# Softmax attention of a two-layer encoder step: 512-key head pairs processed in rounds with 128-key pairs, 384-key with 256-key, the sample's last

### What does this kernel compute?

```python
logits = jnp.einsum('bthd,btkd->bhtk', q, k_sel) * ATT_SCALE
bias = rel_bias[t5_bucket(sel_pos - q_pos[None, :, None])]
logits = logits + jnp.moveaxis(bias, 3, 1)
logits = jnp.where(valid[:, None], logits, -jnp.inf)
p = jax.nn.softmax(logits, axis=-1)
return jnp.einsum('bhtk,btkd->bthd', p, v_sel)
```

### What was edited?

The pairs get an order of their own, `B_PAIRS`: 512 keys and 128 keys in turn, four times; then 384 and 256 in turn; then the sample's four pairs. Every function finds tile and pair there. Since two tiles now alternate, each has its own columns of the mask buffers (`MASK_AT`), so that a kept far mask is not overwritten. `yb_out` handles two pairs of different tiles, so it is two copies instead of one. The number of matmuls, exponents, bias additions and mask copies stays as it was; so do QA's groups, which go with the position of a pair and not with its tile.

```diff
+B_PAIRS = ([(t, m) for m in range(PAIRS) for t in (0, 4)] + [(t, m) for m in range(PAIRS) for t in (1, 2)]
+           + [(3, m) for m in range(PAIRS)])
+
+MASK_AT = {0: 0, 4: 384, 1: 0, 2: 256, 3: 0}
...
                 def logits(p):
-                    ti, m = divmod(p, PAIRS)
+                    ti, m = B_PAIRS[p]
...
                 def transpose_probs(s):
-                    ti, h = divmod(s, NH)
+                    ti = B_PAIRS[s // 2][0]
...
                     v.tensor_tensor_reduce(out=prob[0:n, c, 0:nk], in0=ps[0:n, s % 4, 0:nk],
-                                           in1=mask_bias[0:n, s % 2, 0:nk], scale=1.0, scalar=-TAKEN,
+                                           in1=mask_bias[0:n, s % 2, MASK_AT[ti]:MASK_AT[ti] + nk], scale=1.0, scalar=-TAKEN,
...
                 def yb_out(r):
-                    ti, m = divmod(2 * r, PAIRS)
-                    _, t0, n, _, _, _, _ = tile_of(*BT_ORDER[ti])
                     dve.wait_ge(s_pv, L * NBP + 2 * r + 2)
-                    v.tensor_copy(qy[:, m:m + 2, t0:t0 + n],
-                                  ps[:, 6, 0:256].rearrange("p (a n) -> p a n", a=2)[:, :, 0:n]).then_inc(s_yb, 1)
+                    for p in (2 * r, 2 * r + 1):
+                        ti, m = B_PAIRS[p]
+                        _, t0, n, _, _, _, _ = tile_of(*BT_ORDER[ti])
+                        last = v.tensor_copy(qy[:, m, t0:t0 + n], ps[:, 6, 128 * (p % 2):128 * (p % 2) + n])
+                    last.then_inc(s_yb, 1)
...
                 def masked_bias(s):
-                    ti, h = divmod(s, NH)
+                    ti, m = B_PAIRS[s // 2]
+                    h = 2 * m + s % 2
...
-                    pool.wait_ge(s_mask, L * N_IDX + min(ti + 1, N_IDX))
+                    pool.wait_ge(s_mask, L * N_IDX + (ti + 1 if ti < N_IDX else 1))
...
-                    mb = mask_bias[0:n, s % 2, :]
-                    if h < 2 and far:
+                    mb = mask_bias[0:n, s % 2, MASK_AT[ti]:MASK_AT[ti] + nk]
+                    if m == 0 and far:
```

### What did one profiled run look like?

The page is one execution under the profiler, slowest core; times in us unless marked ns, Lnnn a source line. Parts: engine busy times, 40 slices in busy tenths (PEclk is TensorE's granted clock), DMA queues, the critical chain, the costliest instruction groups (busy, mean ns, idle before and its releaser), DMA issues.

```text
span 1060.9 us, 18633 instructions
## 1 busy us (share of the span) xinstructions
PE 1006.5 (95%) x7557; PEld 920.8 (87%) x7557; DVE 587.4 (55%) x1171; ACT 491.5 (46%) x856; POOL 498.5 (47%) x334
## 2 busy tenths in 40 slices
PE   1899999999999999999998999989999999999997
PEld 1788998878889999998778899977888999999975
DVE  6659997667983101101583899976799321100137
ACT  1355335667885322222124743466798552222210
POOL 2234455443654744445434174554365474435540
PEclk9999999999999999999999999999999999999999
DMA  6522353011112224323315223211111122352312
GB/s 196 208 86 65 127 164 125 1 41 41 41 41 80 80 80 139 120 80 120 91 45 211 81 89 108 92 54 41 41 41 41 54 68 82 99 187 88 104 57 89
DMA packets 70073, 95.44 MB, mean 90 GB/s; under 512 B 4458, under 2 KB 61252, under 8 KB 69348
## 3 DMA queue, kind: packets, MB, share of 16 engines
q1 hardware_dynamic: 66068, 82.68, 24.0%
q0 software_dynamic: 3488, 10.46, 2.9%
q10 hardware_dynamic: 432, 1.11, 0.3%
HBM read 79.46 MB, written 14.78 MB: 89 GB/s over the span
## 4 chain that ended last, share of the span: by engine, by line
PE 76%; DVE 13%; issue 3%; ACT 3%; DMA 3%; POOL 2%; SPq 0%; DVEq 0%; ACTq 0%; POOLq 0%
PE ps L514 34%; PE ps L861 10%; PE ps L812 8%; DVE attn L1361 3%; PE ps L727 3%; DVE top L1358 3%; PE ps L537 2%; PE ps L629 2%; PE ps L766 2%; PE ps L787 2%; PE ps L706 2%; PE ps L748 2%; PE ps L610 2%; DMA raw<-in_w_in 2%; PE ps L688 1%
## 5 line engine op out<-in xcount | busy, mean ns | idle before, releaser
L1552 POOL TENSOR_TENSOR w_lo<-raw,w_hi 128x1024 fp32r<-128x1024 f32 (+1 forms) x116 | 282.9, 2440 | 413.0 <-ACT w_hi L912 412.9
L514 PE MATMUL ps<-xT_hi,w_hi 128*128 128x288 f32 x864 | 256.9, 297 | 0.0
L514 PE MATMUL ps<-xT_lo,w_hi 128*128 128x288 f32 x864 | 255.1, 295 | 0.0
L514 PE MATMUL ps<-xT_hi,w_lo 128*128 128x288 f32 x864 | 255.1, 295 | 0.0
L912 ACT ACTIVATE w_hi<-raw 128x1024 fp32r<-128x1024 f32 (+1 forms) x116 | 121.1, 1046 | 104.6 <-PE ps L514 72.7
L1513 DVE TENSOR_TENSOR qy<-qy,ps 128x576 f32<-128x576 f32 x32 | 24.1, 754 | 253.8 <-PE ps L514 253.8
L514 PEld LDWEIGHTS ps<-xT_hi,w_hi 128*128 128x128 f32 x864 | 162.8, 188 | 1.3 <-issue 1.1
L514 PEld LDWEIGHTS ps<-xT_lo,w_hi 128*128 128x128 f32 x864 | 162.8, 188 | 0.0
L514 PEld LDWEIGHTS ps<-xT_hi,w_lo 128*128 128x128 f32 x864 | 162.7, 188 | 0.0
L961 ACT ACTIVATE qy<-ps,bias 128x576 f32<-128x576 f32 x34 | 25.3, 744 | 126.3 <-PE ps L514 126.2
L1643 POOL TENSOR_TENSOR attn<-attn 128x1024 f32<-128x1024 f32 (+1 forms) x24 | 54.2, 2259 | 59.0 <-DVE attn L1450 59.0
(11 more groups left out here) (202 smaller groups left out, 2293.2 us busy)
## 6 DMA issues: line engine op xcount, KB each, us to landing
raw<-in_w_in SPq DMA_DIRECT2D x44, 1024.0 KB, 5.2
raw<-in_w_out SPq DMA_DIRECT2D x8, 1024.0 KB, 5.0
x_kept<-x_nat SPq DMA_DIRECT2D x2, 2560.0 KB, 11.7
x_nat<-x_kept SPq DMA_DIRECT2D x2, 2560.0 KB, 11.2
raw<-in_w_proj_a SPq DMA_DIRECT2D x8, 512.0 KB, 3.6
raw<-in_w_proj_b SPq DMA_DIRECT2D x8, 512.0 KB, 4.7
x_nat<-in_x_prompt SPq DMA_DIRECT2D x4, 512.0 KB, 7.6
out<-stage POOLq DMA_DIRECT2D x8, 256.0 KB, 4.1
```

Of the source, the lines that this page charges most:

```text
L514: last = mm(out, a, b[:, HALF * half:HALF * (half + 1)], start=(k == 0 and i == 0), stop=(k == n - 1 and i == 2))
L1552: g.tensor_tensor(lo, src, hi.bitcast(f32), ALU.subtract).then_inc(s_lo, 1)
```

### What were the times without the change?

| | |
|---|---|
| median of 3 runs | 1062.8 us (1060.13 to 1064.84) |
| profiled execution | 1062.7 us |
| its span | 1060.9 us |
| PE busy | 1006.5 us, 95% |
| DVE / ACT / POOL busy | 55% / 46% / 47% |
| mean granted PE clock | 0.995 |

### Faster or slower?

Run time stayed within half a per cent, up by 0.5%.

| | before | changed |
|---|---|---|
| median (5 runs each) | 1060.22 us | 1067.34 us |
| range | 1059.77 to 1064.84 | 1066.10 to 1068.59 |
| profiled execution, span | 1062.7, 1060.9 us | 1067.37, 1065.6 us |

The ratio on record is 1.005, with a 95% interval of 1.0034 to 1.0066 (the two medians alone would give 1.0067). The changed kernel is slower, by just the 0.5% that the prediction took for the line between "same" and "slower"; on which side of that line it lies is open.

A forecast was written before the change was run, and what follows sets the result against it. The tensor engine, waiting on a chain through GpSimd's subtraction, was taken as the bound. Layer 0 +0.25, layer 1 +1.55, together +1.8, plus 0.3 for slow clock: 1062.7 + 2.1 = 1064.8 us, range 1058 to 1071.

The forecast's parts named there:

- What bounds the stage: Softmax stage: a chain from E through GpSimd's subtraction, bias, exps and moves to QA sets rounds, not key counts alone.
- E: Moment ScalarE empties bank 7 for the odd half of a QA unit; next-but-one round start forecast 9.7, 9.3, 8.95 us later.
- Rounds 0 and 1: Softmax stage's first rounds, second pairs shrink to 128 keys: -2.4 us in layer 0, 1.4 from the clock; -1.5 in layer 1.
- T0: Moment the tensor engine starts round 0 of a layer's softmax stage.
- The rival of the clock: Waits in the softmax rounds make the clock fall more often: 1.5 us each, three more falls give 1069.3; chance 0.15.
- Rounds 2 and 3: Softmax stage: less weighing, but about 1.4 us of new waits in round 3; -0.8 us in layer 0, -0.4 in layer 1.
- Rounds 4 to 9: Softmax stage: round 4 -0.1 us, rounds 5 and 6 +0.5, round 7 +0.2, rounds 8 and 9 +1.55, per layer.
- Round 10: Last softmax round weighs sample pairs instead of 128-key ones, +0.7 us, and transposes more blocks, +0.35: +1.05 a layer.
- What follows: After round 10: last sample pairs' weighing, mostly hidden by a 0.55 us wait, and a second bank-6 copy; together +0.25 us.
- that end of the range: If VectorE lacks room in the rounds, ten extra bank-6 copies of 0.2 us would cost 2 us a layer.
- The shared port: VectorE masks head 12 0.8 us after GpSimd's subtraction; rival: biases go first, 0.5 us more at three places a layer, 1067.8; chance 0.10.
- The early gain stays: Rival: rounds 0 and 1 lose their idleness and rounds 3, 6, 9 don't grow; 4.2 us gained a layer, 1054.3; chance 0.15.

The follow-up runs named there:

- experiment 2: Changed kernel with GpSimd's weight subtraction moved behind the biases of rounds 3, 6 and 9; ratio to before 1.000, median 1061.03 us.
- experiment 3: Kernel before the change with GpSimd's weight subtraction moved behind the next round's biases; ratio to before 0.9968.
- experiment 9: Light-pair-first order on the changed kernel's code, but with the 128-key pair second in rounds 3, 6 and 9; ratio to before 0.996.
- kernel 5: Changed kernel plus twelve unused filler matmuls per layer, six before each of two waiting transpose groups in round 1; ratio to before 1.0025.
- experiment 1: Changed kernel's two-copy code with unmixed tiles in the order 512, 384, 256, 128, sample; ratio to before 1.0004.
- kernel 4: Changed kernel's code in another order, one 128-key pair first in each of rounds 1, 3, 6 and 9; ratio to before 0.9943, median 1054.95 us.
- experiment 6: Half of the change: only 384-key and 256-key pairs share rounds, 512 first, sample and 128 last as before; ratio to before 1.0012.
- kernel 7: Half of the change: 512-key with 128-key pairs mixed, then 384, 256 and sample tile by tile; ratio to before 1.0048, median 1065.35 us.
- Kernel 8: Changed kernel's code with one 128-key pair first in rounds 1, 3, 6 and 9, plus the late GpSimd subtraction; ratio to before 0.9926, 1053.19 us.

### Why was the prediction right or wrong?

The forecast was 1064.8 us, 2.1 above the kernel before, in a range of 1058 to 1071; measured were 1067.34 us, 7.1 above before by the medians and 4.7 by the profiled spans. The range holds it. "Same" fits only as far as a ratio of 1.005 lies on a line drawn at 0.5%, and that is luck: the order costs what was forecast within 0.8 us a layer, but the clock was booked on the wrong side.

*What bounds the stage*: right, and this is the best part of the prediction. The moments E of the changed kernel in layer 0, from ScalarE's timeline:

```profile
191.16 0.62 ACT L1036 ACTIVATE attn<-ps,bias_q 64x64 f32<-64x64 f32 x2
...
211.36 0.62 ACT L1036 ACTIVATE attn<-ps,bias_q 64x64 f32<-64x64 f32 x2
...
230.86 0.62 ACT L1036 ACTIVATE attn<-ps,bias_q 64x64 f32<-64x64 f32 x2
```

E to the next-but-one round start is 9.67 us (200.83 - 191.16), 9.29 and 8.93; 9.7, 9.3 and 8.95 were forecast. Experiments 2, 3 and 9 each move only what stands on the chain from E, and the rounds follow.

*Rounds 0 and 1*: the order's part was right, the clock's was not. The last transposes were put at 183.4 and 184.6; with T0 1.27 sooner they started at 182.25 and 183.43, which is 183.52 and 184.70 on the old clock of events. At full clock (kernel 5) the two rounds take 11.93 us in layer 0 and 13.15 in layer 1, as the 12 and 13 that were forecast; in the changed kernel they took 12.66 and 14.24. The step that failed is "Layer 0: -2.4 us, 1.4 of it from the clock". It counted the end of the slow stretch as gained, though waits of the same size stayed. The matmuls behind the second wait of round 1 ran at half rate again, from the fourth on in layer 0 and nearly from the first in layer 1:

```profile
184.04 0.44 PE L732 MATMUL ps<-xT_hi,w_hi 128*128 128x288 f32 x1
...
185.24 0.44 PE L732 MATMUL ps<-xT_hi,w_lo 128*128 128x288 f32 x1
...
696.35 0.44 PE L732 MATMUL ps<-xT_lo,w_hi 128*128 128x288 f32 x1
...
698.02 0.44 PE L732 MATMUL ps<-xT_hi,w_lo 128*128 128x288 f32 x1
```

These start 0.24 us apart, 1.2 GHz for 288 columns, instead of the 0.13 of full clock. Kernel 5 prices it: 1.5 us a layer, as the rival had it, 3 us for the two falls of the changed kernel. (The 1.4 was too much for round 1 alone besides: by the prediction's own rows 2.90 - 1.75 = 1.15 of it was the clock, and the other 0.36 of that fall lay in round 2.)

*The kernel before*: "the difference is nothing" was luck of three runs. Their median was 1062.8, that of five is 1060.22. The profiled execution that the forecast starts from had two falls (one near 107 us, one in the stage). Of the executions of before beside experiments 1 to 8, those with a mean clock of 0.998 took 1059.6 to 1060.8 us, those with 0.993 took 1062.6 to 1063.4. So the execution at the median of before, with 1060.22 us, probably had no such fall to give back (its clock is not on record), while all five of the changed kernel have the low mean clock; that fits medians that differ by 7.1 us and profiled spans that differ by 4.7.

*Rounds 2 and 3*: right but for the clock. At full clock kernel 5 has 7.38 + 7.09 = 14.47, and 14.45 was forecast; in the changed kernel the tail of the fall made it 15.22 and 14.86. The waits for ScalarE's moves in round 3 are 0.19 and 0.89 us; 1 us or more was the sign to look for.

*Rounds 4 to 9*: -0.1, +0.5, +0.2, +1.55 were forecast; +0.04, +0.62, +0.22, +1.64 came.

*Round 10*: mis-sized. The weighing was right (1.36 us). The transposes of the sample pairs were taken as 0.35 more for the round; from the first transposes to the end of the round it is 4.58 us (242.14 to 246.72) against 3.78 (241.84 to 245.62) before, so +0.8. The round was 6.93 instead of the forecast 6.5. The rows of before, a group of two transposes and the QA matmul behind it, twice:

```profile
241.84 0.44 PE L688 MATMUL ps<-ident,attn 128*128 128x128 f32 x2
242.03 0.38 PE L727 MATMUL ps<-xT_hi,w_hi 128*128 128x288 f32 x1
...
243.71 0.38 PE L688 MATMUL ps<-ident,attn 128*128 128x128 f32 x2
243.85 0.38 PE L727 MATMUL ps<-xT_hi,w_hi 128*128 128x288 f32 x1
```

and of the changed kernel, with six:

```profile
242.14 0.57 PE L693 MATMUL ps<-ident,attn 64*128 64x64 f32 x6
242.64 0.40 PE L732 MATMUL ps<-xT_hi,w_hi 128*128 128x288 f32 x1
...
244.42 0.57 PE L693 MATMUL ps<-ident,attn 64*128 64x64 f32 x6
244.92 0.40 PE L732 MATMUL ps<-xT_hi,w_hi 128*128 128x288 f32 x1
```

The next matmul starts 0.50 us after the group's start both times, instead of 0.19 and 0.14: each pair costs 0.3 to 0.4 more, where the prediction had 0.35 for both together.

*What follows*: 0.25 was forecast, and 0.06 came. The matmul of the earlier trace rows at 255.83, 10.21 us after T11, stands 10.27 after it (at 256.99) and has lost its 0.55 us wait: that wait took up the weighing of the last sample pairs and the copy. The copies in the rounds cost nothing (experiment 1), so that end of the range had nothing behind it.

*The shared port*: the forecast's count was right. VectorE's timeline in round 3 of the changed kernel:

```profile
194.34 2.01 DVE L1401 TENSOR_SCALAR attn<-attn,row_inv 128x128 f32<-128x128 f32 x2
196.44 0.69 DVE L1384 CUSTOM_DVE_ANT_0 attn<-ps,attn 128x512 f32<-128x512 f32 x1
```

GpSimd's timeline beside it:

```profile
193.26 2.38 POOL L1558 TENSOR_TENSOR w_lo<-raw,w_hi 128x1024 fp32r<-128x1024 f32 x1 [4.09 <-ACT w_hi L917]
195.61 1.30 POOL L1627 TENSOR_TENSOR attn<-mask,bias_near 128x256 f32<-128x256 bf16 x2
```

Head 12 is masked at 196.44, 0.80 after the subtraction's end at 195.64. As to the subtraction, the rule of the Trainium skill (SBUF — State Buffer, "SBUF: two separate sides") agrees with this row: the two normalisations of 128 columns, 2.01 us together where the same two take 0.48 in round 0 (179.68), are held to its end. The further 0.5 us, for GpSimd's biases going first, did not come, at none of the three places of layer 0: in rounds 6 and 9 the first masking starts 0.85 and 0.76 us after the subtraction's end (216.71 after 215.86, 236.10 after 235.34).

*The sum*: for the two stages the forecast had 0.0 and +1.3, and 0.3 for the clock; +2.37 and +3.62 came. The late rounds were 0.8 us a layer too low, 0.45 of it in round 10. The rest is the clock: 1.5 in layer 0, which had been booked as gained, and 1.5 in layer 1, for which 0.3 had been put in for both layers together. At full clock the order costs 2.1 us in layer 1, for which 1.3 was forecast. In the spans, T0 coming 1.27 sooner hid a part. The rival of the clock was thus half right: its price was, but the stages had one fall more than in the profiled execution of before, not three.

*The early gain stays*: wrong for this order. Rounds 3 and 9 grew as forecast, and kernels 2 and 4 show what it needs: a subtraction out of the way, or a light pair behind it.

Kernel 8 beats both versions: 1053.19 us, 0.7% below the kernel before and 1.2% below the changed one (0.9926 / 1.005).

### What carries over to other kernels?

When work is spread evenly over rounds, ask first which round has another job in its queues; the light piece belongs right behind that job, and experiment 9 shows that its place within the round is worth 0.6 us each time. A stall that is only made shorter may keep the engine's clock low all the same, so the slow stretch is not to be booked as gained. Before comparing profiled stretches, look where the clock fell in each: here one fall, 1.5 us, is as large as most of the effects under study. Moving a job that isn't needed soon out of the way (experiments 2 and 3) cures the same waits without any reordering.

### What did the runs show of the hardware?

The same instructions in the same order (rounds 0 to 2 of layer 1 in the changed kernel and in kernels 2 and 7) ran at a granted clock of 0.91 in one execution (14.24 us for rounds 0 and 1) and at 1.00 in two others (13.13 and 13.16). Rounds 0 and 1 of layer 0 in the kernel before and in kernel 1, which are the same too, took 14.29 us at 0.91 and 13.13 at full clock. So two waits of 0.6 to 1.2 us in round 1 were followed by a fall in some executions and not in others. Twelve matmuls a layer without a purpose, put into the two waits, held the clock and made the kernel faster, 1.0025 (1.0013 to 1.0036) against 1.005 (1.0034 to 1.0066). Waits are not the only place of a fall: in the profiled execution of before the clock was 0.85 and 0.50 from 106 to 108 and 108 to 110 us, where the rows show the tensor engine busy throughout (28.00 of 28.00 us between 100 and 128). What tips it in one execution and not in another was not tried.
